# Every third xBC block's short convolution on VectorE instead of TensorE

### What does this kernel compute?

```python
def causal_depthwise_conv(u, hist, w):
    width = w.shape[0]
    seq = u.shape[1]
    full = jnp.concatenate([hist.astype(u.dtype), u], axis=1)
    out = full[:, 0:seq] * w[0]
    for k in range(1, width):
        out = out + full[:, k:k + seq] * w[k]
    return out, full[:, seq:]

...
    xbc_c, ssm_conv_new = causal_depthwise_conv(xbc, ssm_hist, ssm_conv_w)
    xbc_c = jax.nn.silu(xbc_c + ssm_conv_b)
    xs, bm, cm = jnp.split(xbc_c, [SSM_D_INNER, SSM_D_INNER + SSM_GROUPS * SSM_STATE], axis=-1)
```

### What does the change do?

Blocks c with c % 3 == 2 (8 of 24 in each tile) are convolved on DVE: one multiply and three multiply-adds over the shifted row of `xb`, with an f32 result in `sA`, from which ScalarE takes the SiLU. Their diagonals are not built and their 4 matmuls are gone. The transposes of every block come 3 instead of 2 blocks behind its projection. `dg` alternates over the blocks that are left on TensorE.

```diff
+def on_dve(c):
+
+    return c % 3 == 2
...
-        if 2 <= c < 22:
-            o.append(("xT", t, c - 2))
+        if 3 <= c < 23:
+            o.append(("xT", t, c - 3))
...
+    def wait_conv(e, n):
+
+        if n >= 0:
+            d = on_dve(n % 24)
+            e.wait_ge(S("cv_dv" if d else "cv_mm"), conv_no(n, d))
...
                 n = t * 24 + c
+                if on_dve(c):
+                    continue
+                m = conv_no(n, False)
                 bank = take(RT[t], step, (S("silu"), n + 1))
                 pe.wait_ge(S("xb_cp"), n + 1)
-                pe.wait_ge(S("dg"), n + 1)
+                pe.wait_ge(S("dg"), m)
                 for k in range(4):
-                    ins = pe.eng.matmul(bank[:, :], dg[n % 2][:, k, :], xb[n % 2][:, k:k + T], start=k == 0, stop=k == 3)
+                    ins = pe.eng.matmul(bank[:, :], dg[m % 2][:, k, :], xb[n % 2][:, k:k + T], start=k == 0, stop=k == 3)
                 ins.then_inc(S("cv_mm"), 1)
...
-                act.wait_ge(S("cv_mm"), n - 1)
+                wait_conv(act, n - 2)
                 act.wait_ge(S("hst"), n - 1)
                 copy(xb[n % 2][:, 3:3 + T], bank[:, :]).then_inc(S("xb_cp"), 1)
             elif kind == "cv":
                 _, t, c = step
                 n = t * 24 + c
-                act.wait_ge(S("cv_mm"), n + 1)
+                wait_conv(act, n)
...
-                act.eng.activation(out=dst, in_=BANK[step][:, :], func=AF.Silu, bias=cb[:, c:c + 1]).then_inc(S("silu"), 1)
+                act.eng.activation(out=dst, in_=sA[conv_no(n, True) % 2][:] if on_dve(c) else BANK[step][:, :], func=AF.Silu, bias=cb[:, c:c + 1]).then_inc(S("silu"), 1)
...
-                dve.wait_ge(S("cv_mm"), n - 1)
+                wait_conv(dve, n - 2)
                 dve.wait_ge(S("hst"), n - 1)
-                dve.eng.tensor_copy(b[:, 0:3], histB[:, c, :])
-                diag(dg[n % 2], cw[:, c, :], 4).then_inc(S("dg"), 1)
-                dve.wait_ge(S("dg"), n + 1)
+                if on_dve(c):
+                    chain(dve.eng.tensor_copy(b[:, 0:3], histB[:, c, :]))
+                else:
+                    m = conv_no(n, False)
+                    dve.eng.tensor_copy(b[:, 0:3], histB[:, c, :])
+                    dve.wait_ge(S("cv_mm"), m - 2)
+                    diag(dg[m % 2], cw[:, c, :], 4).then_inc(S("dg"), 1)
+                    dve.wait_ge(S("dg"), m)
                 dve.wait_ge(S("xb_cp"), n + 1)
                 dve.eng.tensor_copy(histB[:, c, :], b[:, T:T + 3]).then_inc(S("hst"), 1)
+            elif kind == "cv" and on_dve(step[2]):
+                _, t, c = step
+                n = t * 24 + c
+                m = conv_no(n, True)
+                y, b = sA[m % 2][:], xb[n % 2]
+                dve.wait_ge(S("hT"), t * 22)
+                if m > 2:
+                    dve.wait_ge(S("silu"), [k for k in range(n) if on_dve(k % 24)][-2] + 1)
+                dve.wait_ge(S("xb_cp"), n + 1)
+                chain(ts(y, b[:, 0:T], cw[:, c, 0:1], ALU.mult))
+                for k in (1, 2):
+                    chain(stt(y, b[:, k:k + T], cw[:, c, k:k + 1], y, ALU.mult, ALU.add))
+                stt(y, b[:, 3:3 + T], cw[:, c, 3:4], y, ALU.mult, ALU.add).then_inc(S("cv_dv"), 1)
```

More of the change, by code:

```diff
@@ L151, in norm_turn, with conv_no @@
     return [(k, which, t, j) for j in subs for k in ("nxn", "nev")]
+def on_dve(c):
+    return c % 3 == 2
+def conv_no(n, dve):
+    return sum(1 for k in range(n + 1) if on_dve(k % 24) == dve)
 def state_units(w):
@@ L1283, in act_program @@
                 act.wait_ge(S("hT"), t * 22)
+                act.wait_ge(S("silu"), (t + 1) * 24)
                 act.eng.activation(out=sA[nn][:], in_=BANK[step][:, :], func=AF.Tanh, scale=0.5).then_inc(S("sg"), 1)
```

### What did one profiled run look like?

How to read it: one execution, slowest core, us unless ns; L and a number is a source line. 1 busy time by engine, 2 the same in 40 slices (tenths; PEclk the granted TensorE clock), 3 DMA queues, 4 the chain that set the end, 5 groups by cost and what they waited for, 6 DMA issues and landing times.

```text
span 2360.1 us, 36838 instructions; the slowest of 8 cores (2346.3 to 2360.1 us)
## 1 busy us (share of the span) xinstructions
PE 1935.2 (82%) x12066; PEld 933.8 (40%) x12066; DVE 974.2 (41%) x2139; ACT 905.9 (38%) x2029; POOL 398.0 (17%) x514
## 2 busy tenths in 40 slices
PE   3698857868789974787999986688999986689897
PEld 2354423323334442343444443343344443344453
DVE  3233646312214265643326266553335245552312
ACT  2343554202306454522326444431345545441211
POOL 0001323100000132301211133221120043120000
PEclk9899979988999996998999997899999998799999
DMA  7768645899994442355666353257565322125332
GB/s 169 175 155 184 152 115 123 213 216 227 212 234 150 134 117 63 101 188 195 233 217 207 112 136 90 55 148 265 190 241 181 121 94 89 37 85 171 122 139 86
DMA packets 65049, 362.32 MB, mean 154 GB/s; under 512 B 7344, under 2 KB 8880, under 8 KB 37712
## 3 DMA queue, kind: packets, MB, share of 16 engines
q1 hardware_dynamic: 44960, 252.40, 31.0%
q0 software_dynamic: 19904, 107.55, 23.4%
HBM read 351.44 MB, written 82.93 MB: 184 GB/s over the span
## 4 chain that ended last, share of the span: by engine, by line
PE 61%; DMA 13%; ACT 9%; issue 8%; DVE 8%; POOL 1%; DVEq 0%; SPq 0%; ACTq 0%; POOLq 0%
PE ps L630 28%; PE ps L908 5%; DMA WR<-wpk 5%; PE ps L719 4%; PE ps L858 4%; PE ps L875 3%; PE ps L701 3%; DMA wsc<-WR 3%; ACT Ltt L1194 3%; DMA MCt<-nrm_bc 2%; DVE yb L1377 2%; ACT ynbt L1069 1%; PE ps L635 1%; DMA cons<-consts 1%; PE ps L885 1%
## 5 line engine op out<-in xcount | busy, mean ns | idle before, releaser
L630 PE MATMUL ps<-G,WR 128*128 128x512 bf16 (+1 forms) x4032 | 949.2, 386 | 43.0 <-DMA WR<-wpk 25.9
L630 PEld LDWEIGHTS ps<-G,WR 128*128 128x128 bf16 x4032 | 384.6, 99 | 484.9 <-issue 99.0
L1377 DVE TENSOR_TENSOR MCt<-Ltt,MCt 128x512 bf16<-128x512 bf16 x128 | 111.9, 875 | 198.3 <-ACT Ltt L1194 198.2
L1194 ACT ACTIVATE Ltt<-ps,nbi 128x128 bf16<-128x128 f32 x512 | 146.5, 373 | 115.7 <-PE ps L747 114.0
L908 PE MATMUL ps<-WR,HB 128*128 128x512 bf16 x704 | 158.8, 386 | 14.0 <-DMA WR<-wpk 12.1
L1377 DVE TENSOR_TENSOR HB<-sA,ps 128x512 bf16<-128x512 f32 x88 | 60.5, 687 | 264.0 <-PE ps L630 211.8
L1383 DVE SCALAR_TENSOR_TENSOR sA<-sA,ps 128x512 f32<-128x512 f32 x96 | 65.9, 687 | 218.9 <-PE ps L875 139.4
L1298 ACT ACTIVATE sA<-ps 128x512 f32<-128x512 f32 x88 | 52.6, 597 | 200.8 <-PE ps L630 200.7
L858 PE MATMUL ps<-G,WR 128*128 128x512 bf16 x512 | 128.3, 396 | 0.9 <-DVE X L1383 0.9
L781 PE MATMUL ps<-cstb,ynbt 128*128 128x128 bf16 x256 | 26.3, 229 | 110.7 <-ACT ynbt L1069 110.7
L875 PE MATMUL ps<-YN,WR 128*128 128x512 bf16 x512 | 116.9, 382 | 0.0
(11 more groups left out here) (249 smaller groups left out, 2720.6 us busy)
## 6 DMA issues: line engine op xcount, KB each, us to landing
WR<-wsc SPq DMA_DIRECT2D x105, 1024.0 KB, 5.5
WR<-wpk POOLq DMA_DIRECT2D x39, 1024.0 KB, 11.8
WR<-wsc SPq DMA_DIRECT2D x48, 768.0 KB, 4.9
wsc<-WR SPq DMA_DIRECT2D x35, 1024.0 KB, 11.0
WR<-wpk POOLq DMA_DIRECT2D x16, 768.0 KB, 10.2
wsc<-WR SPq DMA_DIRECT2D x16, 768.0 KB, 8.1
G<-st_ssmT POOLq DMA_DIRECT2D x11, 1024.0 KB, 7.9
sssmT<-G POOLq DMA_DIRECT2D x11, 1024.0 KB, 6.7
```

Source lines behind the costliest of these rows:

```text
L630: ins = pe.eng.matmul(bank[:, 0:cn], w3[:, k, c0:c0 + 128], G1[:, k, 0:cn], start=k == 0, stop=k == 7)
L1194: ins = act.eng.activation(out=Lt[n % 3][:, hh, :], in_=BANK[step][:, hh * 128:(hh + 1) * 128], func=AF.Exp, bias=nbi[:, h0 + hh:h0 + hh + 1])
L1377: return dve.eng.tensor_tensor(out=out, in0=in0, in1=in1, op=op)
```

### How fast was the old version?

| | before |
|---|---|
| time, median of 3 runs | 2505.46 us (2368.98 to 2618.74) |
| the profiled execution's own time | 2361.66 us |
| its span, slowest core | 2360.1 us |
| mean granted clock of TensorE, slowest core | 0.928 |
| busy PE / DVE / ACT / POOL | 1935.2 / 974.2 / 905.9 / 398.0 us |
| chain that ended last, by engine | PE 61%, DMA 13%, ACT 9%, issue 8%, DVE 8% |
| convolution matmuls (L701) in that chain | 3.2% of the span |

### What did the forecast say?

TensorE was taken to bound the xBC stage before, with a ScalarE-DVE loop as long after the change. About 4 us lost in each of tiles 1 to 3 and 3 us won in tile 0 gave +9 us: 2515 us, range 2365 to 2615.

### Faster or slower?

Run time went up by 1.5%.

The changed kernel is slower: the ratio of its time to that of the kernel before is 1.0151 (95% interval 1.0126 to 1.0175), about 36 us. Its median was 2404.53 us (2402.23 to 2542.69, 4 runs), that of the kernel before 2437.22 us (2363.98 to 2618.74, 4 runs); in some runs the cores of one die ran at a lower clock whatever the kernel, and only the ratio leaves those out, which is why the two medians seem to say the opposite.

A forecast was written before the change was run, and what follows sets the result against it.

The forecast's parts named there:

- TensorE sets the pace: xBC stage: projections (1.73 us) and convolutions (0.86 us) follow each other, one block every 2.81 us; TensorE busy 68 to 74 us.
- at most 28 us leave their path: TensorE, xBC stage: convolution matmuls of 32 blocks at 0.86 us each removed, at most 28 us or 1.1%.
- The mechanism: ScalarE copies block c+1, then stands at block c's SiLU until DVE's chain, started behind its work for c+1, ends.
- 3.3 us: DVE's chain per block: four operations of 0.69 us plus three idle gaps of 0.17 us; 26 us per tile.
- 71 and 76 us, against stages of 70 and 76: ScalarE's 45.3 and 50.4 us busy plus 26 us standing: the new ScalarE-DVE loop is as long as the old stage.
- a few us for DVE's other work: xBC stage: DVE's other work ahead of a chain lengthens the ScalarE-DVE loop by some us.
- 4 us of loss per tile: xBC stages of tiles 1 to 3: about 4 us lost in each.
- DVE has room: xBC stage: DVE, 32 to 44 us busy, can take the added 26 us per tile.
- Tile 0: xBC stage of the first tile: 3 us won, against losses in tiles 1 to 3.
- The level: Whole kernel: 2515 us predicted, in effect no change against 2505 us for the unchanged kernel.
- the prediction's 0.69 us: DVE: time of a comparable operation, taken for each of the chain's four operations per block.

### Why was the prediction wrong?

The main cause of the measured 1.5% loss is ScalarE's program order. ScalarE stood idle for 3.2 us on average (101.7 us for 32 blocks) at the SiLU of a block convolved on DVE until DVE had finished it, and the copy of the next projected row stood behind that SiLU, so TensorE ran out of rows. When ScalarE alone was told to copy the next row first (with a third row buffer, which was not tried apart), and DVE's work and order were left as they are, the ratio went from 1.0151 to 0.9981 (0.9964 to 0.9997).

- **What bounds the stage, and what is saved.** The prediction said that TensorE sets the pace and that at most 28 us leave its path. The bound held, and about half of it could be had: with DVE's chain cut to one operation, so that only one tap of four is computed, the kernel took 0.994 of the time before, some 14 us less.
- **The mechanism.** It named the right one: ScalarE stands in program order at the SiLU of block c until a chain ends that starts a block late. It put the chain at 3.3 us and the standing at 26 us per tile; the trace shows 0.49 + 2.46 us, with a gap 3.05 us, for the chain and 24.6 us of standing in tile 1.
- **The step that failed** is "71 and 76 us, against stages of 70 and 76": ScalarE's busy time plus its standing was taken as the length of the stage, from which, with a few us for DVE's other work, came 4 us of loss per tile and 9 us in all. A loop through three engines is longer than that sum. In tile 1, from DVE's first to its last copy of a row's end (the 3 tokens that the next tile needs), ScalarE was busy 39.9 us and stood 24.6 us at DVE: 64.5 us, just the 64.3 us that the stage took before. But it waited another 10 us for TensorE and others, which the forecast left out, and the stage took 74.5 us. While ScalarE stood, TensorE finished what it had and then waited itself, so that ScalarE waited for it in turn. Tiles 2 and 3 lost 13.4 and 11.5 us, since the sample group's state copies on ScalarE stood behind the SiLUs as well: TensorE waited 9.5 and 8.8 us for these copies, 1.2 and 1.3 before. By the ratio the net loss was some 36 us, four times the forecast.
- **The term left out** is TensorE's clock. TensorE's idle time in the four stages rose from 8.0 to 49.4 us, and its mean granted clock there, 0.96 to 1.00 before, was 0.90 to 0.93: after 4.49 us of idle time eight matmuls took 3.62 us instead of 1.89, which is 1.2 instead of 2.4 GHz. So the busy time fell by 3.9 us where some 24 us of matmuls had left. The Trainium skill, "TensorE: Matmul & The Clock Gate", section "What's actually happening", says "the default state is throttled, and activity releases the throttle"; the trace agrees: 0.50 behind those 4.49 us, 1.00 again some us of matmuls later. That the matmuls were gone did not lower the clock by itself: with DVE's chain cut to one operation they were equally gone, the clock was at 1.00 and 0.98 in tiles 1 and 2, and the busy time fell by 24.1 us.
- **Room on DVE.** The prediction said that DVE has room. By busy time it had (52 of 84 us), but not by order. With the same load and nobody waiting for it, and all convolutions on TensorE, the kernel took 1.0085 (1.0063 to 1.0106) of the time before. Part of that goes with two cores' clock: in the profiled run these had 0.82 and 0.84 in tile 1's stage, for a reason that stays open, and on the six others the four stages were some 6 us longer than before. With the row copy first, TensorE's busy time in the four stages fell by 20.4 us and its idle time rose by 17.0, to 25.0 us, half of it waits for diagonals that DVE built late: the saved matmuls and the new waits about cancel. With both moves, the chain earlier and the row copy first, the kernel took 1.0005 of the time before, with TensorE waiting 4.7 us for diagonals in tile 1.
- **The later transposes** had no term. Alone they cost 0.24% (0.06 to 0.41).
- **Tile 0** was to win 3 us and lost 2.5: its stage has the same loop, in which ScalarE stood 24.2 us. With ScalarE's order changed it won 8.7 us.
- **The level.** 2515 us was 9 us added to 2505, the median of three runs scattered from 2369 to 2619 us. Two of the four runs of the kernel before took 2364 and 2369 us, and three of the four of the changed one 2402 to 2406 us. The range held 2404.53 us only because it was made wide for that scatter; that says nothing for the forecast.

The Trainium skill, "PSUM — Partial Sum Buffer", section "Engine vs sequencer instructions", says that the queues of ScalarE, VectorE and GpSimd are "strict FIFO". The trace agrees: ScalarE sat idle for 3.41 us at a SiLU, and for the last 2.2 us of it a finished projection waited to be copied behind it.

### What carries over to other kernels?

When work moves to another engine, look at what stands behind its consumer in that engine's program, not only at how long the new work takes: in tile 1, 24.6 us of standing ahead of the copy that feeds TensorE went with a loss of 1.5% of the kernel, 12.9 us behind it with none. A loop through several engines in program order is as long as its dependent steps in turn; busy time plus one wait is only a lower bound. Price TensorE's idle time with the slower matmuls after it: here 41 us more of it also ate some 20 of the 24 us that the removed matmuls had saved.

### What did the runs show of the hardware?

A DVE multiply-add with its scalar read from a tile took 751 ns for 512 columns (`sA<-xb,cons,sA`), and 747 ns where another operand lay in PSUM (`G<-ps,sB,G`); with an immediate scalar the same instruction took 687 ns (`sA<-sA,ps`). So the extra 60 ns goes with the scalar's place in these rows, not with the row's type or memory, which the prediction's 0.69 us lacked: 0.19 us per chain of three. The first multiply, f32 out of a bf16 row, took 484 ns.
